# Routing phase: low parts of the weight units made on POOL ahead of its look-ups, in place of VectorE

## What was changed

The subtraction that makes a low part gets a second form for POOL. POOL issues it in head h in front of that head's look-up (and alone in the eighth head, which POOL doesn't look up); VectorE's search no longer has it. What it waits for (the high part) and what it signals are the same.

```diff
+    def lo_on_pool(self, pool, n, slot):
+        K = self.K
+        pool.wait_ge(K.w_hi_done, n + 1)
+        self.nc.gpsimd.tensor_tensor(K.wlo[slot][:, :], K.raw[slot][:, :], K.whi[slot][:, :].bitcast(F32),
+                                     ALU.subtract).then_inc(K.w_lo_done, 1)
...
         @block.gpsimd
         def _(pool):
-            for h in range(LOOKED_UP):
+            for h in range(PH):
+                S.lo_on_pool(pool, h + U_PQ + 2, h % 2)
+                if h == LOOKED_UP:
+                    break
                 pool.wait_ge(x_eq, 2 * h + 2)
                 pool.wait_ge(fr_done, 2 * h + 2)
...
                 nc.vector.tensor_copy(f16[:, :, :, :], i16[:, :, :, :]).then_inc(f_done, 1)
-                S.lo(dve, h + U_PQ + 2, h % 2)
                 dve.wait_ge(top_done, h + 1)
```

## The computation

```python
q = (xi @ w_pq).reshape(TOK_BLOCK, PEER_HEADS, 2, PEER_DQ // 2)
s = jnp.einsum('thcd,hckd->thck', q, sub_keys).astype(jnp.float32)
top_s, top_i = lax.top_k(s, PEER_TOPK)
cand_s = (top_s[:, :, 0, :, None] + top_s[:, :, 1, None, :]).reshape(TOK_BLOCK, PEER_HEADS, -1)
cand_i = (top_i[:, :, 0, :, None] * N_KEYS + top_i[:, :, 1, None, :]).reshape(TOK_BLOCK, PEER_HEADS, -1)
best_s, pos = lax.top_k(cand_s, PEER_TOPK)
idx = jnp.take_along_axis(cand_i, pos, axis=-1)
gate = jax.nn.softmax(best_s, axis=-1).astype(xi.dtype)
```

## Baseline

| | us |
|---|---|
| time, median of 3 runs (lowest to highest) | 2844.09 (2843.44 to 2845.14) |
| profiled execution: time / span | 2842.91 / 2841.2 |
| TensorE busy in the span | 2572.2 (91%) |
| VectorE busy | 2141.5 (75%) |
| ScalarE busy | 1136.0 (40%) |
| POOL busy | 866.9 (31%) |

### Profiler output for the unedited kernel

One profiled execution on the slowest core, in us unless ns is written; L12 is line 12 of the kernel. 1 busy time (PEld: TensorE's weight loads), 2 busy tenths in 40 slices (PEclk: granted clock), 3 DMA queues, 4 the chain that ended last, 5 costly groups with the idle time before them and its releaser, 6 DMA issues. The chain is left out here.

```text
span 2841.2 us, 39212 instructions
## 1 busy us (share of the span) xinstructions
PE 2572.2 (91%) x14998; PEld 2225.5 (78%) x14998; DVE 2141.5 (75%) x3785; ACT 1136.0 (40%) x1882; POOL 866.9 (31%) x623
## 2 busy tenths in 40 slices
PE   5979999978999998798799978799999999999996
PEld 4867778768888787697688678688888888888885
DVE  3646667661588787433399887799999999999998
ACT  4324445442466565322343376233333223333332
POOL 0000000000466676110024266243333443343431
PEclk8989999989999999799899999899999999999998
DMA  6521112123223222433221347999999999999995
GB/s 242 208 110 49 49 64 82 64 82 126 83 98 124 77 82 84 148 141 113 102 73 64 114 124 262 401 416 410 413 413 409 415 412 408 411 415 409 412 408 233
DMA packets 166393, 621.49 MB, mean 219 GB/s; under 512 B 14880, under 2 KB 83264, under 8 KB 105664
## 3 DMA queue, kind: packets, MB, share of 16 engines
q1 hardware_dynamic: 124736, 340.03, 32.2%
q0 software_dynamic: 36864, 268.45, 23.1%
q10 hardware_dynamic: 4608, 10.52, 1.2%
HBM read 559.39 MB, written 59.56 MB: 218 GB/s over the span
## 5 line engine op out<-in xcount | busy, mean ns | idle before, releaser
L2308 POOL DMA_INDIRECT p_uv<-in_uv_rows,merged x256 | 397.7, 1553 | 633.6 <-DVE merged L2475 573.2
L2475 DVE SCALAR_TENSOR_TENSOR merged<-p_uv,p_sw,merged 128x1024 f32<-128x1024 f32 x256 | 328.5, 1283 | 7.5 <-DVE p_sw L2465 0.4
L2328 PE MATMUL p_pa<-h2D,w_hi 128*128 128x384 f32 x896 | 316.9, 354 | 6.6 <-DVE w_lo L2429 4.4
L2458 DVE CUSTOM_DVE_ANT_0 p_uv<-p_uv,merged 128x1024 f32<-128x1024 f32 x256 | 307.9, 1218 | 15.2 <-DMA p_uv<-in_uv_rows,merged 15.1
L2330 PE MATMUL p_pa<-h2D,w_lo 128*128 128x384 f32 x896 | 301.9, 337 | 0.0
L2329 PE MATMUL p_pa<-h2D,w_hi 128*128 128x384 f32 x896 | 301.8, 337 | 0.0
L2343 PE MATMUL p_py<-w_hi,p_wh 128*128 128x512 f32 x672 | 268.0, 399 | 21.1 <-DVE w_lo L2429 20.9
L2429 DVE TENSOR_TENSOR w_lo<-w_raw,w_hi 128x2048 fp32r<-128x2048 f32 x110 | 251.6, 2287 | 40.0 <-ACT w_hi L2372 40.0
L2372 ACT ACTIVATE w_hi<-w_raw 128x2048 fp32r<-128x2048 f32 x110 | 210.4, 1913 | 167.6 <-DMA w_raw<-in_w_stream 90.2
L2344 PE MATMUL p_py<-w_lo,p_wh 128*128 128x512 f32 x672 | 266.7, 397 | 0.0
L2345 PE MATMUL p_py<-w_hi,p_wl 128*128 128x512 f32 x672 | 266.7, 397 | 0.0
(11 more groups left out here) (379 smaller groups left out, 6261.4 us busy)
## 6 DMA issues: line engine op xcount, KB each, us to landing
w_raw<-in_w_stream SPq DMA_DIRECT2D x174, 1024.0 KB
t_ada<-in_w_ada SPq DMA_DIRECT2D x16, 1024.0 KB, 10.1
g_pairs<-e_st SPq DMA_DIRECT2D x4, 4096.0 KB, 16.1
p_g<-g_pairs SPq DMA_DIRECT2D x64, 256.0 KB
xc_dram<-c_xc SPq DMA_DIRECT2D x8, 1284.0 KB, 4.5
g_late<-e_st SPq DMA_DIRECT2D x2, 4096.0 KB, 12.1
p_g<-g_late SPq DMA_DIRECT2D x64, 128.0 KB
p_ve<-in_v_early SPq DMA_DIRECT2D x8, 1024.0 KB, 13.6
```

The source lines that it names most:

```text
L2308: nc.gpsimd.indirect_dma_start(uv[:, k % RING, :], None, K.uv_rows, bass.IndirectOffsetOnAxis(K.sidx[:, t, c:c + 1], 0)).then_inc(K.gather ...
L2328: nc.tensor.matmul(ps_a[m][:, :], wh[:, k, cols], K.h2D[0][:, k, :], start=k == 0, stop=False)
L2458: nc.vector.tensor_tensor_reduce(uv[:, b, 0:D], uv[:, b, 0:D], K.hrow[:, t, :], 1.0, 0.0, ALU.mult, ALU.add, sa[:, at:at + 1]).then_inc(do ...
L2475: nc.vector.scalar_tensor_tensor(ys[:, t, :], uv[:, b, D:2 * D], sw[:, at:at + 1], ys[:, t, :], ALU.mult, ALU.add).then_inc(v_done, 1)
```

## On the chip

New time over old: 1.0027, so close to no change.

The kernel became slower: 2851.98 us (median of 10 runs) against 2844.09 us, a ratio of 1.0027 with a 95% interval of 1.0018 to 1.0037. The ratio leaves out one disturbed run of each series. The forecast was 2832 us.

A forecast was written before the change was run, and what follows sets the result against it. The prediction took VectorE and TensorE as nearly full in routing, TensorE waiting for VectorE's late low parts. Shorter heads (7.7 us) plus closed tail gaps (about 4 us) summed to 12 us: 2832 us, range 2826 to 2841.

The forecast's parts named there:

- POOL's price: Routing phase: nearest POOL row takes 3864 ns for 1280 columns, so an estimated 6.2 us for a low part of 2048.
- TensorE loses 12.4 us over six heads: Routing phase: TensorE takes 141.52 us over six heads, 23.59 each against 21.53 alone; the 12.4 us difference is waiting.
- the head that the forecast took as free of waits: Routing phase: head from 1443.09 to 1464.62 us that waits for no unit, giving TensorE's own need of 21.53 us.
- Taking 18.3 us off VectorE: Routing phase: eight subtractions of 2284 ns leave VectorE for POOL; VectorE's search then no longer sets the pace.
- POOL needs about 6.2 us for a low part: Routing phase: estimated time of POOL's subtraction for 2048 columns, from a row of 3864 ns for 1280.
- The look-up starts 5.6 us after the score copy: Routing phase: look-up waits for ScalarE's replicas, lasts 10.7 us; next low part ready at 22.5 us, wanted at about 21.
- A head takes about 22.3 us and the whole gains 12 us: Routing phase: heads of 22.3 us, not 23.59, save 7.7 us over six; with the tail's about 4 us, sum 12.
- a delay of 1.5 us: Routing phase: low part comes about 1.5 us later than TensorE wants it, once in two heads' distance.
- The gaps in TensorE's tail close: Phase's tail: VectorE's last search comes some 16 us sooner, so early products' load waits, about 4 us, close.
- The strongest way to the other side: POOL's subtraction takes over 9 us or slows VectorE's searches; about 2849 us. Slower by over 0.2% had chance 0.06.

## Review

### Why the prediction was wrong

The kernel is slower because VectorE stands still while POOL subtracts. When POOL's new 4.5 us subtraction is running and VectorE comes to an instruction that reads two tensors in SBUF (the on-chip memory that the tiles of the search lie in), VectorE waits until POOL's instruction has ended. The addition of 128x120 that builds the candidates went from 306 to 2595 ns in the mean, 18.4 us over eight heads (17.5 of it beside the subtraction, the rest beside the look-up in the second head), and a cast lost another 4.2 us; what the change takes off VectorE is 18.3 us. A head of VectorE's search went from 24.82 to 25.55 us, and the phase from 224.5 to 231.3 us. With the subtraction left on POOL and only delayed until VectorE had cast the indices, the kernel took 2833.34 us, 10 us under the kernel before; with a useless subtraction on POOL and the low parts back on VectorE it took 2858.27 us. The first shows that the move gains time once POOL's subtraction meets no such instruction, the second that a subtraction which meets one costs 15 us though nobody waits for its result.

The Trainium skill states this on the page "SBUF — State Buffer", section "Who interferes with whom": VectorE's second tensor input comes through a read interface that it shares with POOL, and whichever starts first keeps it for its whole instruction. The traces agree: with POOL's subtraction set right behind the build of the candidates, a product of 128x80 that takes 0.24 us took 4.34 us beside a subtraction of 4.51 us, and ended 0.1 us after it. The page also counts casts that use both ports among the blocked; the one cast in the changed kernel that met POOL took 4.43 us in place of 0.24, though no run shows which ports it used.

The trace of the kernel before seems to hold the same effect already, the other way round, in the very row that the forecast took for POOL's price. Three of its four products on POOL took 4.14 us and one 3.04 us; the long ones began 0.16 us after a VectorE product with two tensors in SBUF had started (VectorE and POOL, then POOL's short one):

```profile
1231.03 1.48 DVE L1638 TENSOR_TENSOR o_mb<-o_mb,o_gb 128x1280 f32<-128x1280 f32 x1
1231.19 4.14 POOL L1581 TENSOR_TENSOR o_ga<-o_ga,o_rrow 128x1280 f32<-128x1280 f32 x1 [15.64 <-ACT o_ga L1611]
```

```profile
1212.51 3.04 POOL L1581 TENSOR_TENSOR o_ga<-o_ga,o_rrow 128x1280 f32<-128x1280 f32 x1 [61.28 <-ACT o_ga L1611]
```

VectorE's product ended at 1232.51; without the 1.32 us until then POOL's takes 2.82 us, which scales to an estimated 4.5 us for 2048 columns, the time that a low part took. No run tested this reading by itself.

Point by point:

- *VectorE and TensorE are both nearly full, and TensorE loses 12.4 us over six heads waiting for late low parts.* Right in kind. The list of waits books 8.6 us; the rest is mainly TensorE's own work, which took 23.2 and 23.3 us in the two heads whose mean granted clock was 0.93 and 0.94, against 21.5 us in the head that the forecast took as free of waits.
- *Taking 18.3 us off VectorE makes its search shorter than TensorE's head, so that it no longer sets the pace.* This step failed. It counted POOL and VectorE as independent. The search grew by 0.73 us a head: 2.20 us went with the subtraction and 2.92 us of stand-still came (the four additions took 3.62 us, before 0.70). Its second half failed even without the stand-still: with POOL's subtraction delayed until the cast, VectorE was still busy for 24.2 of 25 us and TensorE waited up to 0.9 us a head for a low part that had waited for VectorE's cast, so VectorE's head of 22.62 us still set the pace.
- *POOL needs about 6.2 us for a low part.* Mis-sized: it needed 4.54 us. The nearest row, 1280 columns in 3864 ns, is the mean of the four products above, and by that reading it has stand-still in it. The "GPSIMD Engine Reference" of the Trainium skill gives 4497 ns for 2048 floats with two inputs (section 3.1); the low parts here took 4.51 to 4.61 us.
- *The look-up starts 5.6 us after the score copy, and the low part is there at 22.5 us.* The start held in the first head only (5.62 us; the low part was there at 21.1 us, POOL being quicker than priced). Later heads' look-ups waited for VectorE's comparisons, 60.4 us in six waits, and they had done so in the kernel before, 83.2 us in six, which the forecast left out. With the subtraction delayed until the cast the look-up did start 5.62 us after the score copy (1515.47 and 1521.09).
- *A head takes about 22.3 us and the whole gains 12 us.* With the subtraction delayed until the cast these numbers came: score copies 22.39 us apart in the mean of six, 2833.34 us for 2832 forecast. The agreement is partly luck. The forecast made its 22.3 us from TensorE's 21.53 us and half of a delay of 1.5 us; the run got there by VectorE's 24.82 us less the 2.20 us that a subtraction had cost it, and its score copies lie 22.6 us apart from the fourth on.
- *The gaps in TensorE's tail close.* They did with the subtraction delayed until the cast: the last nine early products ran as one piece of 46.6 us, with no wait. In the changed kernel they still had waits of 2.1 and 4.5 us for loads that ScalarE issues behind VectorE's search, and the last four products began 8.7 us later than before (1622.15 against 1613.42; the phase itself had begun 1.1 us later).
- *The strongest way to the other side* named a POOL that slows VectorE's searches, at 2849 us. The engine was right and the form was not: the searches for maxima kept their times beside POOL (2.03 us for ten), and a few short instructions took the whole loss.

### What to carry to other kernels

Before work moves from VectorE to POOL, list what VectorE executes while POOL would be running, and look for instructions with two tensor inputs in SBUF, or casts, among them: each can cost the rest of POOL's instruction, however small it is itself. Place POOL's long instruction beside VectorE work that was seen to keep its time, here the searches for maxima; one wait that delayed POOL by about 2 us (from the end of its look-up at 1509.18 to 1511.37) turned a loss of 8 us into a gain of 10 us. In a profile the stand-still hides as busy time, so compare the mean length of the same instruction in both traces and not only the waits. Before pricing work by a row, look whether its executions differ in length, as 3.04 and 4.14 us did here: a stand-still may already be in the mean.

### What the runs showed of the hardware

A wait of POOL on VectorE set 1 us too early cost 27 us over one set right (2860.53 against 2833.34 us): an instruction of VectorE either misses POOL's subtraction or stands still for what is left of it. POOL's subtraction of some 2000 floats took 4.5 us with two different inputs and rounded output, but 3.57 us for 2032 columns when both inputs were the same tile and the output was plain; which of the two differences makes it faster was not tried.

Two inputs did not make VectorE wait where one of them lay outside SBUF. In the phase behind routing VectorE compares a tile in PSUM (`e_iota`, in TensorE's result memory) with one in SBUF. That takes 1.22 us with POOL idle and 1.21 us when it begins in the middle of a POOL product (kernel before; VectorE, POOL, VectorE):

```profile
1644.46 1.22 DVE L2142 TENSOR_TENSOR h<-e_iota,slotsT 128x1024 f32<-128x1024 f32 x1
...
1645.77 1.90 POOL L2149 TENSOR_TENSOR h<-h,slotsT 128x1024 f32<-128x1024 f32 x1 [39.05 <-DVE h L2142]
1646.74 1.21 DVE L2142 TENSOR_TENSOR h<-e_iota,slotsT 128x1024 f32<-128x1024 f32 x1
```
